# The recurrence's preparation computed among the input products of the first stage

### What does this kernel compute?

```python
def _layer(h, c, lp, mixers):
    mod = silu(c) @ w_ada + b_ada            # 6 x 1024 per token group
    h1 = layer_norm(h) * (1 + scale1) + shift1
    z = h1 @ w_in                            # 896 | 652 | 548 | 768 columns
    mix, states = mixers(z)                  # recurrence, two attentions, convolution
    ...                                      # output product, router, experts
# the recurrence, 4 heads of 64:
z = z + mu * (shifted(z) - z)                # "mix": each column with the token before
w = exp(-0.606531 * sigmoid(w0 + tanh(zw) @ w2))     # decay
a = sigmoid(a0 + za @ a2);  g = sigmoid(zg) @ g2
kk = k * kk_gain;  kk = kk / norm(kk);  k2 = k * (1 + (a - 1) * ka)
# per token: S = S * w - (S kk) (kk a)^T + v k2^T;   y = S r
```

### What does the change do?

The preparation goes into the first block. Behind a chunk j of the input products, PE, ACT each have a `prep(j)` with a part of it, and DVE does nothing but its part (and the copies of `ada`). So that A6, which the low-rank products need, is there first, `PIECES` begins with it, and the order of the chunks is A6, A0 to A5, then as before. For the banks that the preparation needs (4, 5 and 6; `ada(4)` and later have bank 7 alone), the input products have two pairs, `b = 2 * (j % 2)`, and chunk j waits until chunk j-2 has been copied. ACT copies all 24 chunks. `w_ring` has three buffers instead of four; the tokens and parameters lie in space that `mixT` and `zD` take later. The 14 parameter DMAs stand behind the third `w_ada` piece, the state's DMAs behind the piece 3 of `w_in`; the state goes out before piece 11, for which SP waits on `row_ok`. POOL builds the masks at the start of the first block. The second block keeps the turning into rows: the last columns of `zA` (7 transposes), 32 transposes and two more in place of 32 and nine, and the four copies are shared by ACT and DVE.

```diff
-    (0, 256, ["A0", "A1"]), (256, 256, ["A2", "A3"]), (512, 256, ["A4", "A5"]), (768, 128, ["A6"]),
+    (768, 128, ["A6"]), (0, 256, ["A0", "A1"]), (256, 256, ["A2", "A3"]), (512, 256, ["A4", "A5"]),
-RING_IN = 4
+RING_IN = 3
@@ block_front, sync
+            for name, n in PRM:
...
+                sp.dma_start(prow[FIRST_OF[name]:FIRST_OF[name] + n, :], src).then_inc(p_in, 16)
...
+                if n == 10:
+                    sp.wait_ge(row_ok, 1)
+                    for h in range(HEADS):
+                        sp.dma_start(io["out10"][0, :, h].rearrange("s (q v) k -> s q (v k)", q=4),
+                                     Sst[32 * h:32 * h + 32, 0:1024]).then_inc(st_out, 16)
@@ block_front, scalar
+            def prep(j):
+                if j == 1:
+                    act.wait_ge(prep_v, 2)
...
+                elif j == 3:
+                    act.wait_ge(prep_mm, 2)
+                    sigmoids(wW, "rwkv_w0")
+                elif j == 5:
+                    act.wait_ge(prep_mm, 3)
+                    sigmoids(tmp, "rwkv_a0")
+                elif j == 7:
+                    act.wait_ge(prep_mm, 4)
...
+                elif j == 10:
+                    act.wait_ge(prep_v, 5)
+                    act.activation(tmp[:, :, P_], tmp[:, :, P_], ACT.Exp)
+                    act.activation(wW, wW, ACT.Exp).then_inc(prep_a, 1)
...
             for j, (n, i, name) in enumerate(chunks):
-                if j % 2 == 0:
-                    continue
                 act.wait_ge(z_mm, j + 1)
-                b = 2 * (j % 3)
+                b = 2 * (j % 2)
...
+                prep(j)
@@ block_front, tensor
+            def through_lora(p0, p1):
+                for c in range(2):
+                    for bank, x in parts(c, zA[p0:p1, 6, :]):
+                        m = pe.matmul(bank, lora[p0:p1, c * 128:(c + 1) * 128], x, start=True, stop=True)
+                return m
...
+            def prep(j):
+                if j == 0:
+                    pe.wait_ge(p_in, 16 * (len(PRM) + 5))
...
+                elif j == 2:
+                    pe.wait_ge(prep_v, 1)
+                    pe.wait_ge(prep_a, 1)
+                    through_lora(0, 32).then_inc(prep_mm, 1)
+                elif j == 4:
+                    pe.wait_ge(prep_a, 2)
+                    through_lora(32, 64).then_inc(prep_mm, 1)
+                elif j == 6:
...
+                    head_sums(yT).then_inc(prep_mm, 1)
+                elif j == 8:
+                    pe.wait_ge(prep_a, 4)
+                    pe.wait_ge(prep_v, 4)
+                    head_sums(yT).then_inc(prep_mm, 1)
+                elif j == 11:
+                    pe.wait_ge(prep_v, 7)
...
+                elif j == 13:
+                    pe.wait_ge(prep_v, 9)
+                    through_lora(64, 128).then_inc(prep_mm, 1)
+                elif j == 15:
...
-                if j >= 3:
-                    pe.wait_ge(z_ev[(j - 3) % 2], (j - 3) // 2 + 1)
+                if j >= 2:
+                    pe.wait_ge(z_ev, j - 1)
@@ block_front, vector
+            mix(6, 0)
+            v.sem_inc(prep_v, 1)
+            mix(0, 1)
+            evac_ada(4)
...
+            v.wait_ge(prep_a, 4)
+            L(TS(cum, cum, 1e-12, None, ALU.max))
+            L(v.reciprocal(cum, cum))
...
+            v.wait_ge(m_ok, 1)
+            for i in range(2):
+                L(v.tensor_tensor_scan(cum[:, i, P_], notstart, wW[:, i, P_], 0.0, ALU.mult, ALU.add))
@@ block_rwkv, tensor
+            for c in range(7):
+                m = pe.transpose(ps[0:9, c // 4, (c % 4) * 128:(c % 4) * 128 + 128], zlast[:, c, :], ident[:])
+            m.then_inc(mm, 1)
+            to_rows(3, nbW)
+            to_rows(2, kapW)
+            pe.wait_ge(lo_ok, LO0 + 1)
...
+            pe.wait_ge(row_ok, 2)
+            to_rows(0, kk)
+            pe.wait_ge(row_ok, 3)
+            to_rows(1, v_)
+            pe.wait_ge(ev, 4)
```

More of the change, by code:

```diff
@@ L8 @@
+import itertools
 from contextlib import ExitStack
@@ new lines, in block_front @@
+    par = lambda name, i: column(small, name, i)
+    vec = G["vec"]
+    wW, tmp, gg, kk, k2, bk, cum, kapW, nbW = (vec[:, i] for i in range(9))
+    r_, k_, v_ = zA[:, 0:2], zA[:, 2:4], zA[:, 4:6]
+    yT, bonus, beta = mixT[:, 0:2], mixT[:, 2:4], mixT[:, 4:6]
+    Sst = mixT[:, 2:6].rearrange("p c n -> p (c n)")
+    S0 = Sst[:, 0:1024].rearrange("p (a b) -> p a b", a=16)
+    S1 = Sst[:, 1024:2048].rearrange("p (a b) -> p a b", a=16)
+    masks, bones, stack64 = G["masks"], G["bones"], G["stack64"]
@@ L174, in block_front, with parts @@
+    mU, mUI, nUI, nU8, nL8, mB8, mB16, mB32 = (masks[:, i] for i in range(8))
+    vsel, ssel, v16, sk, y16, vx = (G[n] for n in ("vsel", "ssel", "v16", "sk", "y16", "vx"))
+    P_ = slice(0, SEQ)
+    p_in, s_in, m_ok = G["p_in"], G["s_in"], G["m_ok"]
+    prep_mm, prep_v, prep_a = G["prep_mm"], G["prep_v"], G["prep_a"]
+    st_out, row_ok = G["st_out"], G["row_ok"]
+    def parts(c, x):
+        return [(ps[:, 4 + c, :], x[:, P_]), (ps[:, 6, 8 * c:8 * c + DEC], x[:, SEQ:NTOK])]
     hT = sbt(ctx, "hT", [128, KD, NTOK])
@@ L311, in ada, with head_sums @@
                 mm.then_inc(ada_mm, 1)
+            def through_lora(p0, p1):
+                for c in range(2):
+                    for bank, x in parts(c, zA[p0:p1, 6, :]):
+                        m = pe.matmul(bank, lora[p0:p1, c * 128:(c + 1) * 128], x, start=True, stop=True)
+                return m
+            def head_sums(src):
+                for c in range(2):
+                    for bank, x in parts(c, src[:, c]):
+                        m = pe.matmul(bank, bones[:], x, start=True, stop=True)
+                return m
@@ new lines, in _ @@
+            v.sem_inc(prep_v, 1)
+            mix(0, 1)
+            evac_ada(4)
+            mix(1, 2)
+            mix(2, 3)
+            evac_ada(5)
+            mix(3, 4)
+            for i in range(2):
+                L(TS(kk[:, i], k_[:, i], par("rwkv_kk", i), None, ALU.mult))
+            L(TT(yT, kk, kk, ALU.mult))
+            v.sem_inc(prep_v, 1)
+            mix(4, 5)
+            evac_ada(6)
+            mix(5, 6)
+            v.wait_ge(prep_a, 3)
+            for i in range(2):
+                L(TS(k2[:, i], tmp[:, i], 1.0, par("rwkv_ka", i), ALU.subtract, ALU.mult))
@@ new lines, in _ @@
+            L(STT(k2, k2, 1.0, k_, ALU.add, ALU.mult))
+            v.wait_ge(prep_mm, 4)
+            L(TT(yT, r_, k2, ALU.mult))
+            for i in range(2):
+                L(TS(yT[:, i], yT[:, i], par("rwkv_rk", i), None, ALU.mult))
+            v.sem_inc(prep_v, 1)
+            evac_ada(7)
+            v.wait_ge(prep_a, 4)
+            L(TS(cum, cum, 1e-12, None, ALU.max))
+            L(v.reciprocal(cum, cum))
+            L(TT(kk, kk, cum, ALU.mult))
+            L(TT(bk, kk, tmp, ALU.mult))
@@ L871, in _ @@
             L(TT(u, zD[:, 2:4, :], zD[:, 4:6, :], ALU.mult))
             v.sem_inc(lo_ok, 1)
-            for i in range(2):
-                L(TS(kk[:, i], k[:, i], par("rwkv_kk", i), None, ALU.mult))
-            L(TT(yT, kk, kk, ALU.mult))
-            v.sem_inc(lo_ok, 1)
-            step()
-            step()
-            for i in range(2):
-                L(v.tensor_copy(halves(gg[:, i]), pair(2 * i)))
-            L(v.tensor_copy(urow[:], ps[0:DEC + 2, 4, 0:GW]))
-            v.sem_inc(row_ok, 1)
```

622 lines of the change are left out of this document (297 added, 325 removed).

### What does the profiler show before the change?

One profiled execution on the slowest core, in us unless ns is written; L12 is line 12 of the kernel. 1 busy time (PEld: TensorE's weight loads), 2 busy tenths in 40 slices (PEclk: granted clock), 3 DMA queues, 4 the chain that ended last, 5 costly groups with the idle time before them and its releaser, 6 DMA issues. The chain is left out here.

```text
span 2133.6 us, 51812 instructions
## 1 busy us (share of the span) xinstructions
PE 1622.6 (76%) x20898; PEld 1116.4 (52%) x20899; DVE 936.7 (44%) x2347; ACT 224.8 (11%) x582; POOL 266.1 (12%) x515
## 2 busy tenths in 40 slices
PE   4999617848786764945998759879889898988665
PEld 3878517838554332433665436546556565665321
DVE  3000385554588674674443314324334343433128
ACT  1000111103444100000000000000000000000000
POOL 0000200004201400000111101111111111111021
PEclk9999758967658867967999979979989999999766
DMA  9741100032410141635999999999995689989983
GB/s 302 267 141 43 53 11 1 1 120 102 197 81 1 41 198 63 258 153 226 405 410 412 415 413 396 399 414 411 413 412 220 271 330 411 414 334 395 413 308 140
DMA packets 132048, 533.17 MB, mean 250 GB/s; under 512 B 19611, under 2 KB 36048, under 8 KB 97474
## 3 DMA queue, kind: packets, MB, share of 16 engines
q1 hardware_dynamic: 110426, 474.66, 56.3%
q0 software_dynamic: 19952, 56.76, 7.1%
q10 hardware_dynamic: 1600, 0.79, 0.2%
HBM read 509.20 MB, written 24.95 MB: 250 GB/s over the span
## 5 line engine op out<-in xcount | busy, mean ns | idle before, releaser
L2757 PE MATMUL ps<-wgu,xTm 128*32 128x256 f32 x10112 | 607.1, 398 | 100.4 <-DMA wgu<-in_moe_wgu 88.0
L2757 PEld LDWEIGHTS ps<-wgu,xTm 128*32 128x32 f32 x10112 | 400.4, 115 | 295.5 <-issue 160.7
L2825 DVE STREAM_TRANSPOSE gs<-ps 128x256 f32<-128x256 f32 x158 | 71.0, 450 | 450.6 <-PE ps L2757 450.6
L2770 PE MATMUL ps<-wd,aT 128*32 128x256 f32 x2528 | 162.9, 400 | 76.1 <-issue 44.3
L348 PE MATMUL ps<-hT,w_ring 128*128 128x260 f32 (+2 forms) x768 | 172.8, 386 | 2.0 <-DVE hT L390 2.0
L2770 PEld LDWEIGHTS ps<-wd,aT 128*32 128x32 f32 x2528 | 92.5, 113 | 144.3 <-issue 118.2
L348 PEld LDWEIGHTS ps<-hT,w_ring 128*128 128x128 f32 (+2 forms) x768 | 140.6, 184 | 32.3 <-issue 4.8
L2851 DVE COPY orow<-ps 128x256 f32 x79 | 33.6, 425 | 192.6 <-PE ps L2770 192.6
L2718 POOL COPY gidx<-rowtok 128x1 int32 (+1 forms) x79 | 14.3, 181 | 827.9 <-DVE xTm L2818 827.9
L2802 ACT ACTIVATE ones<-hx 128x128 f32<-128x128 f32 x79 | 24.5, 310 | 746.6 <-DVE hx L2829 746.6
L2714 POOL DMA_INDIRECT xg<-h_dram,gidx x79 | 79.6, 1007 | 64.6 <-POOL gidx L2718 63.0
(11 more groups left out here) (657 smaller groups left out, 1869.4 us busy)
## 6 DMA issues: line engine op xcount, KB each, us to landing
wgu<-in_moe_wgu SPq DMA_DIRECT2D x128, 2048.0 KB, 25.1
wd<-in_moe_wd SPq DMA_DIRECT2D x32, 2048.0 KB, 34.4
room<-in_moe_wd SPq DMA_DIRECT2D x16, 2048.0 KB, 31.7
mixT<-in_moe_wd SPq DMA_DIRECT2D x16, 2048.0 KB
ada_ring<-in_w_ada SPq DMA_DIRECT2D x12, 2048.0 KB, 12.1
w_ring<-in_w_in SPq DMA_DIRECT2D x10, 1024.0 KB, 5.4
outbuf<-orow POOLq DMA_DIRECT2D x79, 128.0 KB, 8.4
outbuf<-zD SPq DMA_DIRECT2D x8, 512.0 KB
```

The costliest lines, as they stand in the source:

```text
L2757: m = pe.matmul(ps[32 * c:32 * c + 32, p, 0:256].rearrange("r (s j f) -> r s j f", s=2, j=4), xT[:, k, :], blocks[:, :, p, :, c, :], start ...
L2770: m = pe.matmul(ps[32 * c:32 * c + 32, 6, 0:256], aT[:, k, :], wd[b][k // 4][:, k % 4, 256 * c:256 * c + 256], start=(k == 0), stop=(k == ...
L2825: v.transpose(gs[:, p], ps[:, p, 0:256]).then_inc(gu_ev, 1)
```

### How fast was the old version?

| | |
|---|---|
| median of 3 runs | 2140.08 us (2139.82 to 2140.50) |
| the profiled execution | 2135.92 us, span 2133.6 us |
| PE busy | 1622.6 us, 76% of the span |
| DVE busy | 936.7 us, 44% |
| ACT, POOL busy | 224.8 us, 266.1 us |
| mean granted TensorE clock | 0.854 of 2.4 GHz |

### What was predicted before the run?

Two opposite neighbours were taken as the bound: a PE-full stretch, then a DVE chain with one engine working at a time. -95.8 + 7.0 + 13.3 - 1.5 = -77.0 us gave 2063.1 us, range 2052 to 2080 us.

### What happened to the run time?

Faster: a run takes 3.6% less time than it did.

Four runs of the changed kernel gave a median of 2063.1 us (2061.11 to 2065.02), four runs of the kernel before on the same chip 2139.95 us (2138.72 to 2140.50). The ratio is 0.9642, 95% interval 0.9625 to 0.9658. That is 76.9 us less; the forecast was 77.0 us less and 2063.1 us.

The account below looks back on a forecast made before the run.

Parts of the forecast that it names:

- What goes: From the second block's start to its first gram: 95.8 us of preparation, all taken out.
- What remains in the second block: 41 transposes at full clock 4.5 us, last copy 1.2, semaphores and wait for `u` 1.3; sum 7 us.
- The alternative of 11.5 us: Second block's remaining transposes and copies if PE's clock has fallen: 11.5 us instead of 7.
- What PE gets: First block: low-rank products, head sums, transposes and small matmuls count in full on PE, 13.3 us (11 to 17).
- What is meant to be hidden: First block: DVE's and ACT's preparation, 71 us at most on DVE, is done before PE needs it.
- The two places that were named: Chunk 2 (sigmoid and tanh, 4.4 us against 9.0) and chunk 11 (sample-token copies, 5.5 us against 9.0).
- What the tile loop gets: First pair of the tile loop, with PE warm, takes as long as the second: -1.5 us.
- Steps that come late: Rival, chance 0.12: preparation steps late in the first block, 9 us plus 7 for a half-clock chunk; 2070 to 2080 us.
- The clock behind it is another: Rival, chance 0.05: later stages, starting 77 us earlier, get another clock; under 4 us expected, else 2055 or 2072 us.
- PE did not lose its clock in the first block: Rival, chance 0.02: PE pauses at chunks and drops to half clock, up to 191 us more; 2254 us.
- the possible other end of the block: Rival, chance 0.01: state DMAs or DVE's last step end the first block, showing only if 35 us late.
- The sum: Whole kernel: -95.8 + 7.0 + 13.3 - 1.5 = -77.0 us, giving 2063.1 us in the median.

Follow-up runs that it names:

- serial: Changed kernel with all its edits, but the preparation stands behind the last chunk instead of among the chunks (only ten parameter transposes stay behind chunk 0); 2121.95 us.
- halves: Changed kernel with the five low-rank products and head sums cut into four matmuls of 252 to 268 columns instead of two of 512 and two of 8; 2062.98 us.
- pe_more: Changed kernel with the low-rank product behind chunk 13 issued four times instead of once; 2068.71 us.
- late1: Changed kernel with one more reciprocal (6.65 us) on DVE just before the copies that chunk 11 waits for; 2064.09 us.
- late3: Changed kernel with three more reciprocals (19.95 us) on DVE just before the copies that chunk 11 waits for; 2080.45 us.
- gap6: Changed kernel with a reciprocal over 1040 columns on DVE behind the last chunk's copy, delaying the first block's end; 2071.26 us.
- the repeat: The changed kernel run once more, unaltered; 2063.5 us.

### Why was the prediction right, point by point?

*What goes.* The stretch of 95.8 us is gone. From the block's start to the first gram it is now 5.8 us in place of 95.8. Of the saving, `serial` attributes 16.9 us to work that is done earlier or otherwise and 59.6 us, net of what PE took on, to the interleaving. The prediction did not separate the two; its sum did not need it, since it took the whole stretch out.

*What remains in the second block.* 7 us predicted, 5.8 measured. The clock was full, as argued. The 41 transposes took 0.11 us each, as said, and the last copy with its semaphores 1.11 us of idle PE; the 1.3 us for the wait for `u` did not come about, since the ten rows of `u` were copied while the next transposes ran. The alternative of 11.5 us was mis-sized: with a pause of 7.94 us the cost of the clock was 1.7 us, because the clock was full again for the later transposes, and the prediction had put all 41 at half clock.

*What PE gets.* 13.3 us predicted. Measured from start to start: three low-rank products 6.76, two head sums 4.16, ten transposes 0.73, 24 small matmuls 0.80, four tiny ones 0.22: 12.7 us. Two terms of the sum were mis-sized and offset each other. The ten transposes and the 24 small matmuls were put at 1.0 us each, more than half of what they took at half clock (1.24 and 1.50 us), and took 0.73 and 0.80. The last chunk's copy moved from 236.06 to 249.92 us, by 13.86 us, of which 0.30 us are the later first chunk, so 13.56 us and not 12.7 came on top. The other 0.9 us stand in no term of the sum: the work that was there before takes a little longer when it is broken up. A chunk between two other pieces takes 7.21 us from start to start (95.84 to 103.05), two in a row take 14.23 us (141.48 to 155.71). Over all chunks but the last this makes 0.76 us, and over the eight `ada` 0.12 us. The 0.2 us for a short matmul were near the 0.15 to 0.16 us that `halves` shows; the 2.2 us for a call held for the low-rank products (2.25) because these cost 0.19 us for another reason. That each PE instruction counts in full is shown from both sides, by `pe_more` (+6.48 us) and `halves` (-1.75 us).

*What is meant to be hidden.* The two places that were named are the tightest, with 4.4 and 3.5 us spare (4.6 and 3.5 predicted); the next is chunk 8 with 5.4 us (ACT is done at 124.95 us, PE comes at 130.33). `late1` and `late3` confirm the second to 0.2 us: waits of 3.25 and 16.62 us, where the delays less 3.5 us are 3.15 and 16.45. DVE was busy 63.26 us there, where "a little under 70" was foretold; I have not placed the difference. Two bank pairs cost nothing, in the changed kernel and alone. The rule of the Trainium skill (TensorE: Matmul & The Clock Gate, section "A second HAM failure mode: psum-queue depth-cycling") names a danger that is not seen here (short pauses between groups of matmuls while TensorE cycles through its result banks): with two pairs the clock was 1.00 over 178.30 us, in which PE had no gap.

*What the tile loop gets.* -1.5 us predicted; 10.57 us became 9.11 us. It was 9.11 us in `gap6` and `serial` too, whose first transposes ran at half clock. So it does not take a PE that was warm before the block, which was the reason given. What these profiles share is a wait of only 1.11 us just ahead of the first gram, and full clock in the grams; before, PE had waited 5.15 us there, and the first grams ran at half clock. That this wait is the cause fits them all, but no run changed it alone.

*The rivals.* Steps that come late cost what `late1` and `late3` show, and none came late. The 7 us for a chunk at half clock behind such a wait was too much: behind 16.62 us it was 2.4 us, behind 3.25 us nothing. The clock behind it is another, within the 4 us allowed. PE did not lose its clock in the first block. DVE, the possible other end of the block, stood ready 30.65 us before the end, and 20 us more did not show.

*The sum.* With the measured terms it is -95.8 + 5.8 + 13.6 - 1.5 = -77.9 us, 0.9 us more than predicted, and the stretch with the first pair shows the same 77.9 us. Of the profiled executions' spans 75.0 us are left, because the stages behind took 2.6 us more and the first chunk began 0.3 us later. That the medians agree with the forecast to 0.1 us is luck; that they agree to 2 us or so is not: the repeat has 2063.5 us, and the kernel before has other medians, up to 2141.54 us.

### What carries over to other kernels?

A chain of small steps on another engine is free beside a stretch in which one engine has no gap, as long as each step is done when that engine comes for it; what counts is the spare time at each meeting point (3.5 us here), not the amount of work (63 us, and 20 more, at no cost). Cost the change as the chain taken out, less what remains, plus every instruction that goes to the full engine, and look first whether part of the chain is mere waiting for data (some 11 us here), which an earlier load ends without any interleaving. Where totals scatter by more than the effect, measure a stretch between two events on the path: it repeated to 0.01 us where medians moved by more than 1 us.

### What did the runs show of the hardware that was not expected?

- A pause of PE of 0.95, 2.94 or 3.25 us between full work left the clock at 1.00; behind 7.94 and 16.6 us it was at half. The two pauses cost 1.7 and 2.4 us beyond themselves. Ahead of the router's stage shorter ones went with a lower clock: 0.79 in the 8 us with a pause of 3.61 us (before), 0.68 in those with 4.16 us (after).
- The same stage of the same program, with the same waits, took 67.5 us in one profile and 65.2 in another; its clock fell at other moments, though PE was busy in 8.00 of 8.00 us in the stretches with 0.89 and 0.79.
- A matmul of 8 columns cost 0.15 to 0.16 us (`halves` against the changed kernel), as much as some 90 columns of a long one by the 0.447 us for 260.
- Breaking up a row of like products costs a little by itself: a chunk took 7.21 us between two other pieces and 7.12 us in a pair, and a call with 32 or 64 rows of weights 1.95 us where one with 128 rows and as many columns took 1.76 us. Together the extra time on chunks and `ada` was 0.9 us here.
